# The first layers' hidden product in two halves of banks, the last norm by rows, and the mixer's rates as columns

## The diff under test

Three parts. `ffn_out`: the first two tiles are multiplied into the upper four banks first, then into the lower four, and the wait for the last hidden block stands behind these two tiles. Last layer norm: it stays by token, is scaled by the gain and shift spread over the partitions (loaded ahead), and is stored in three parts; the turns, the column scaling and the parts for a next product are left out. Mixer: the eight rates are columns of the value tile (136 columns), with their biases from the same table as the sink values, evicted by eight additions to the places where they are used; the keys have the last tile to themselves and are evicted three times, twice for the copy across halves; the matmuls for swap and rates, and their signals, are gone.

```diff
-C_BA = 150
-NCOL2 = 151
+NCOL2 = 150
+VCB = P + 8
...
+        OUT_PARTS = [(0, slice(0, D)), (1, slice(0, 512)), (1, slice(512, D))]
...
+        def in_part(w, slot, u):
+
+            return w[:, slot].rearrange("p a b -> p (a b)")[:, 0:DC * VCB if u == 14 else DC * P]
...
-            sp.wait_ge(block_ready, DC * (NORMS + 1))
-            sp.dma_start(out, X[:, :, LAT]).then_inc(out_done, 16)
-            sp.wait_ge(out_done, 16)
+            for n, (tb, some) in enumerate(OUT_PARTS):
+                sp.wait_ge(y_ready, n + 1)
+                sp.dma_start(out[:, tb, some], y_tok[:, tb, some]).then_inc(out_done, 16)
+            sp.wait_ge(out_done, 16 * len(OUT_PARTS))
...
+                nc.gpsimd.tensor_tensor(rows2[:, R_A:R_A + 4], rows2[:, R_A:R_A + 4], rows2[:, R_DT:R_DT + 4], ALU.add)
...
+            pool.wait_ge(sums_taken, group("ff2_in", LAYERS2 - 1, 5) + 2)
+            pool.dma_start(last_rows[:], lnrow[bass.ds(2 * LAYERS2, 1)].rearrange("a p k c -> (a p) k c")
+                           ).then_inc(rows_in, 16)
...
-            def ffn_out(phase, cols, number, after=None):
+            def ffn_out(phase, cols, ready, after=None):
 
                 width = cols.stop - cols.start
+                s0 = PH[phase][0]
+
+                def part(t, blocks):
+                    for ci in range(2):
+                        for m in blocks:
+                            ins = product(ps[:, m, 0:width], ci * DC + m, s0 + t, hid_hi[:, 2 * t + ci, cols],
+                                          hid_lo[:, 2 * t + ci, cols], t == 0 and ci == 0, False)
+                    return ins
+                pe.wait_ge(sums_taken, group(phase, 0, 0))
+                for t in range(2):
+                    wait_tile(s0 + t, 0)
+                    part(t, range(4, DC))
                 pe.wait_ge(sums_taken, group(phase, 0, 2))
-
-                def body(first):
-                    def run(i, u, s, turn):
-                        wait_tile(s, turn)
-                        for ci in range(2):
-                            blk = bass.ds(i * 8 + 2 * (u + first) + ci, 1)
-                            for m in range(DC):
-                                ins = product(ps[:, m, 0:width], ci * DC + m, s, hid_hi[:, blk, cols], hid_lo[:, blk, cols],
-                                              first == 0 and ci == 0, False)
-                        ins.then_inc(tile_used, 1)
-                    return run
+                for t in range(2):
+                    part(t, range(4)).then_inc(tile_used, 1)
+                pe.wait_ge(operand_ready, ready)
+
+                def body(i, u, s, turn):
+                    wait_tile(s, turn)
+                    for ci in range(2):
+                        blk = bass.ds(i * 8 + 2 * (u + 2) + ci, 1)
+                        for m in range(DC):
+                            ins = product(ps[:, m, 0:width], ci * DC + m, s, hid_hi[:, blk, cols], hid_lo[:, blk, cols],
+                                          False, False)
+                    ins.then_inc(tile_used, 1)
...
-                tiles(phase, 0, pe, body(0), 0, 1)
-                tiles(phase, 0, pe, body(1), 1, 8)
-                tiles(phase, 0, pe, body(9), 9, 1)
+                tiles(phase, 0, pe, body, 2, 8)
...
-            pe.wait_ge(operand_ready, 4)
-            ffn_out("ffn_out0", slice(0, TT), 0, lambda c: squares(2, slice(0, TT), [c], SQ, 0))
+            ffn_out("ffn_out0", slice(0, TT), 4, lambda c: squares(2, slice(0, TT), [c], SQ, 0))
...
-                def key_value(i, u, s, turn):
+                def value_rates(i, u, s, turn):
 
                     wait_tile(s, turn)
                     pe.wait_ge(sums_taken, group("w_in", layer, 15))
-                    b = bank("w_in", 16)
-                    for c in range(DC):
-                        product(ps[:, b, 0:T], c, s, l_hi[:, c, :], l_lo[:, c, :], c == 0, c == DC - 1)
+                    hi = w_hi[:, s % SPLIT].rearrange("p a b -> p (a b)")
+                    lo = w_lo[:, raw_slot(s)].rearrange("p a b -> p (a b)")
                     for kb in range(2):
+                        o, tok = ps[:, bank("w_in", 16), kb * VCB:kb * VCB + VCB], slice(kb * P, kb * P + P)
                         for c in range(DC):
-                            tok = slice(kb * P, kb * P + P)
-                            ins = product_rows(ps[:, b, T + kb * P:T + kb * P + P], DC + c, s, l_hi[:, c, tok],
-                                               l_lo[:, c, tok], c == 0, c == DC - 1)
+                            own = slice(c * VCB, c * VCB + VCB)
+                            mm(o, l_hi[:, c, tok], hi[:, own], start=c == 0, stop=False)
+                            mm(o, l_hi[:, c, tok], lo[:, own], start=False, stop=False)
+                            ins = mm(o, l_lo[:, c, tok], hi[:, own], start=False, stop=c == DC - 1)
                     ins.then_inc(tile_used, 1)
-                tiles("w_in", layer, pe, key_value, 16, 1)
-
-                def rates(i, u, s, turn):
+
+                def keys_in(i, u, s, turn):
 
                     wait_tile(s, turn)
                     pe.wait_ge(sums_taken, group("w_in", layer, 16))
-                    o = ps[0:8, bank("w_in", 17), 0:T]
                     for c in range(DC):
-                        w_h, w_l = w_hi[:, s % SPLIT, c, 0:8], w_lo[:, raw_slot(s), c, 0:8]
-                        mm(o, w_h, l_hi[:, c, :], start=c == 0, stop=False)
-                        mm(o, w_h, l_lo[:, c, :], start=False, stop=False)
-                        ins = mm(o, w_l, l_hi[:, c, :], start=False, stop=c == DC - 1)
+                        ins = product(ps[:, bank("w_in", 17), 0:T], c, s, l_hi[:, c, :], l_lo[:, c, :], c == 0, c == DC - 1)
                     ins.then_inc(tile_used, 1)
+                tiles("w_in", layer, pe, value_rates, 16, 1)
                 pe.wait_ge(n_sq, layer + 1)
                 pass_wait()
                 for j in range(4):
                     ins = mm(ps[:, 4 + j, :], ones, NSQ[:, 2 * j:2 * j + 2, :], start=True, stop=True)
                 ins.then_inc(n_sum, 1)
-                tiles("w_in", layer, pe, rates, 17, 1)
+                tiles("w_in", layer, pe, keys_in, 17, 1)
...
-                pe.wait_ge(kc_in, layer + 1)
-                pass_wait()
-                mm(ps[:, 2, 0:T], swap64, kc[:, 0, :], start=True, stop=True).then_inc(kswap_ready, 1)
-                pe.wait_ge(ba_in, layer + 1)
-                pass_wait()
-                for n in range(4):
-                    for half in HALVES:
-                        ins = mm(ps[half, 3, n * 8:n * 8 + 8], ba[:, n * CH:n * CH + CH], ident[0:8, 0:8],
-                                 start=True, stop=True)
-                ins.then_inc(ba_twice, 1)
                 pe.wait_ge(n_var, layer + 1)
-                pe.wait_ge(kswap_taken, layer + 1)
...
-                turned_norm(layer * 3 + 2)
+                if layer < LAYERS2 - 1:
+                    turned_norm(layer * 3 + 2)
...
-                    if u == 15:
+                    if u in (14, 15):
                         n = s + SPLIT
                         act.wait_ge(raw_full[raw_slot(n)], turn * 16 + 16 * (n // 4 + 1))
                         act.wait_ge(tile_used, turn * 4 + n + 1)
-                        nc.scalar.copy(w_hi[:, n % SPLIT, 0:DC, 0:8], raw[:, raw_slot(n), 0:DC, 0:8]).then_inc(hi_done, 1)
+                        nc.scalar.copy(in_part(w_hi, n % SPLIT, u), in_part(raw, raw_slot(n), u)).then_inc(hi_done, 1)
...
-                dve.wait_ge(rstd_ready, n * 2 + 1)
-                ts(x_tok[:, 0], x_tok[:, 0], negmu[:, 0:1], inv_std[:, 0:1], ALU.add, ALU.mult).then_inc(z_ready, 1)
+                if final:
+                    stt(y_tok[:, 0], x_tok[:, 0], negmu[:, 0:1], last_rows[:, 0], ALU.add, ALU.mult)
+                else:
+                    dve.wait_ge(rstd_ready, n * 2 + 1)
+                    ts(x_tok[:, 0], x_tok[:, 0], negmu[:, 0:1], inv_std[:, 0:1], ALU.add, ALU.mult).then_inc(z_ready, 1)
...
+                if final:
+                    dve.wait_ge(rstd_ready, n * 2 + 1)
+                    stt(y_tok[:, 0], y_tok[:, 0], inv_std[:, 0:1], last_rows[:, 1], ALU.mult, ALU.add).then_inc(y_ready, 1)
+                    stt(y_tok[:, 1], x_tok[:, 1], negmu[:, 1:2], last_rows[:, 0], ALU.add, ALU.mult)
+                    dve.drain()
+                    dve.wait_ge(rstd_ready, n * 2 + 2)
+                    for tb, some in OUT_PARTS[1:]:
+                        stt(y_tok[:, tb, some], y_tok[:, tb, some], inv_std[:, 1:2], last_rows[:, 1, some], ALU.mult, ALU.add
+                            ).then_inc(y_ready, 1)
+                    return
                 dve.wait_ge(rstd_ready, n * 2 + 2)
...
                     elif u == 16:
+                        two = ps[:, b, 0:2 * VCB].rearrange("p (a c) -> p a c", c=VCB)
+                        bias = rows2[:, R_VC:R_VC + P].unsqueeze(1).to_broadcast([P, 2, P])
```

(93 more changed lines are left out.)

## The computation

```python
def swiglu(h, w_in, w_out):
    a, g = jnp.split(h @ w_in, 2, axis=-1)
    return (jax.nn.silu(a) * g) @ w_out
...
IN_SPLITS = (A_QK, A_QK, A_V, H_A, H_A, A_V, B_W, B_W, B_W, C_Q, C_KV, C_KV)
...
    proj = x @ w_in + b_in
    (qa, ka, va, beta_raw, a_raw, za, qb, kb, vb, qc, kc, vc) = jnp.split(proj, split_at, axis=-1)
    o_a = gated_deltanet(qa, ka, va, beta_raw, a_raw, za, conv_w, a_log, dt_bias, gdn_norm_g)
    o_b = chunk_relpos_attention(qb, kb, vb, rel_bias)
    o_c = swa_sink_attention(qc, kc, vc, sinks)
...
    for l in range(DEPTH):
        x = layer_norm(alpha * x + 0.5 * swiglu_2(x, w_ff1_in[l], w_ff1_out[l]), ln1_g[l], ln1_b[l])
        mix = hybrid_mixer(x, ...)
        x = layer_norm(alpha * x + mix, ln2_g[l], ln2_b[l])
        x = layer_norm(alpha * x + 0.5 * swiglu_2(x, w_ff2_in[l], w_ff2_out[l]), ln3_g[l], ln3_b[l])
```

## The kernel as it stood

| | before |
| --- | --- |
| time, median of 3 runs | 3080.16 us (3079.98 to 3082.98) |
| profiled execution, its own time | 3075.36 us |
| its span | 3073.6 us |
| TensorE busy, share of the span | 2937.6 us, 96% |
| VectorE busy | 2003.2 us, 65% |
| ScalarE busy | 1263.0 us, 41% |
| mean granted TensorE clock | 0.981 |
| read from memory | 471.26 MB, 154 GB/s over the span |

### One profiled run, no edit

One profiled execution on the slowest core, in us unless ns is written; L12 is line 12 of the kernel. 1 busy time (PEld: TensorE's weight loads), 2 busy tenths in 40 slices (PEclk: granted clock), 3 DMA queues, 4 the chain that ended last, 5 costly groups with the idle time before them and its releaser, 6 DMA issues.

```text
span 3073.6 us, 45052 instructions
## 1 busy us (share of the span) xinstructions
PE 2937.6 (96%) x17768; PEld 2517.2 (82%) x17768; DVE 2003.2 (65%) x2725; ACT 1263.0 (41%) x1450; POOL 24.1 (1%) x33
## 2 busy tenths in 40 slices
PE   8999999999989889999999898999999999999998
PEld 5896887887867678988889787888888898887886
DVE  5755656675657667477557767775677477677765
ACT  5212224222144455344443533654544344425554
POOL 0000000000000000010000000000100000000000
PEclk9999999999999989999999999999999999999999
DMA  7420343444521135455545323555555543234554
GB/s 286 170 91 27 130 151 130 171 165 156 176 76 69 55 137 190 163 193 191 205 165 178 116 92 137 186 187 192 180 189 190 207 163 138 97 138 157 185 191 151
DMA packets 72058, 474.30 MB, mean 154 GB/s; under 512 B 8016, under 2 KB 9200, under 8 KB 20336
## 3 DMA queue, kind: packets, MB, share of 16 engines
q1 hardware_dynamic: 58352, 418.47, 37.8%
q10 hardware_dynamic: 11520, 41.95, 4.2%
q0 software_dynamic: 2048, 11.92, 1.0%
HBM read 471.26 MB, written 1.05 MB: 154 GB/s over the span
## 4 chain that ended last, share of the span: by engine, by line
PE 86%; DVE 7%; ACT 3%; DVEq 2%; issue 1%; DMA 0%; ACTq 0%; SPq 0%
PE ps L462 18%; PE ps L409 11%; PE ps L410 11%; PE ps L411 11%; PE ps L463 9%; PE ps L415 6%; PE ps L416 6%; PE ps L417 6%; DVE w_lo L1762 2%; PE ps L702 1%; ACT w_hi L1259 1%; DVE w_lo L1816 1%; PE ps L669 1%; PE ps L789 1%; PE ps L808 0%
## 5 line engine op out<-in xcount | busy, mean ns | idle before, releaser
L1762 DVE TENSOR_TENSOR w_lo<-raw,w_hi 128x2048 fp32r<-128x2048 f32 x371 | 850.5, 2292 | 529.5 <-ACT w_hi L1259 528.1
L1259 ACT CAST w_hi<-raw 128x2048 fp32r<-128x2048 f32 x369 | 703.9, 1908 | 788.6 <-PE ps L411 435.6
L462 PE MATMUL ps<-l_both,w_hi 128*128 128x512 f32 x2048 | 721.2, 397 | 8.3 <-DVE l_both L2360 4.1
L463 PE MATMUL ps<-l_both,w_lo 128*128 128x256 f32 x2048 | 573.7, 280 | 0.0
L462 PEld LDWEIGHTS ps<-l_both,w_hi 128*128 128x128 f32 x2048 | 387.1, 189 | 101.4 <-issue 9.6
L463 PEld LDWEIGHTS ps<-l_both,w_lo 128*128 128x128 f32 x2048 | 389.0, 190 | 0.0
L409 PE MATMUL ps<-h_both,w_hi 128*128 128x512 f32 (+1 forms) x736 | 286.8, 390 | 16.9 <-DVE h_both L1823 12.3
L410 PE MATMUL ps<-h_both,w_hi 128*128 128x512 f32 (+1 forms) x736 | 282.2, 383 | 0.0
L411 PE MATMUL ps<-h_both,w_lo 128*128 128x512 f32 (+1 forms) x736 | 281.9, 383 | 0.0
L409 PE MATMUL ps<-l_both,w_hi 128*128 128x256 f32 x848 | 250.2, 295 | 7.9 <-DVE ba L2424 2.9
L410 PE MATMUL ps<-l_both,w_hi 128*128 128x256 f32 x848 | 241.8, 285 | 0.0
(11 more groups left out here) (466 smaller groups left out, 5047.8 us busy)
## 6 DMA issues: line engine op xcount, KB each, us to landing
raw<-in_ws SPq DMA_DIRECT2D x396, 1024.0 KB, 4.8
aT<-in_aw ACTq DMA_DIRECT2D x80, 512.0 KB, 3.5
ln_rows<-in_lnrow POOLq DMA_DIRECT2D x4, 1024.0 KB, 7.0
X<-in_xt SPq DMA_DIRECT2D x1, 2048.0 KB, 17.2
dist<-in_ret_dist POOLq DMA_DIRECT2D x1, 2048.0 KB, 14.1
relB<-in_relb POOLq DMA_DIRECT2D x2, 768.0 KB, 5.6
c_rows<-in_crow POOLq DMA_DIRECT2D x1, 1024.0 KB, 8.4
out<-X SPq DMA_DIRECT2D x1, 1024.0 KB, 4.8
```

The costliest lines, as they stand in the source:

```text
L462: mm(o.rearrange("p (a b) -> p a b", b=T), w_hi[:, s % SPLIT, blk], rhs[:, :, c, :], start=c == 0, stop=False)
L463: ins = mm(o[:, 0:T], w_lo[:, raw_slot(s), blk], rhs[:, 0, c, :], start=False, stop=c == DC - 1)
L1259: nc.scalar.copy(w_hi[:, s % SPLIT], raw[:, raw_slot(s)]).then_inc(hi_done, 1)
L1762: tt(w_lo[:, raw_slot(s)], raw[:, raw_slot(s)], w_hi[:, s % SPLIT].bitcast(F32), ALU.subtract).then_inc(lo_done, 1)
```

## Expected

The prediction took TensorE, busy 96% of the span, to bound the kernel. Savings of 9 and 3 us (hidden products), 6 us (mixer) and 6 us (tail) sum to 24 us: 3080 to 3056 us, range 3046 to 3068.

## On the chip

Run time went down by 1.1%.

| | before | after |
| --- | --- | --- |
| time, median | 3080.07 us (3078.76 to 3082.98, 4 runs) | 3045.34 us (3043.41 to 3048.26, 4 runs) |
| span of the profiled execution | 3073.6 us | 3041.9 us |
| TensorE busy | 2937.6 us | 2920.2 us |
| mean granted TensorE clock | 0.981 | 0.983 |

The ratio is 0.9887, 95% interval 0.987 to 0.9904: 34.7 us faster between the medians, 31.7 us between the two profiled executions.

The account below looks back on a forecast made before the run.

Parts of the forecast that it names:

- the hidden products: Second feed-forward products of the first two layers: TensorE's waits for the hidden activations' copy shrink, 9 us and 3 us.
- the mixer: Mixer, per layer: key swap with its wait and 24 rate matmuls go, gate products start behind VectorE; 3 us each, 6 us.
- the tail: After the last matmul: row-wise scaling should issue the last quarter near 3064.5 and end near 3067, 6 us saved.
- the second hidden product: Feed-forward product with half-as-wide matmuls: 24 take 2.9 us, the split comes late, next tile waits for its own; 3 us.
- the base of 3080 us: Whole kernel: the time before the change, from which the 24 us sum was taken to reach 3056 us.
- the first product: First hidden product: the whole 7.7 us wait and some 1.3 us of slow restart go, 9 us.
- The way to slower: Whole kernel: without rests TensorE's mean granted clock of 0.981 falls by 0.01, costing 31 us, giving 3087; slower 0.02.

## Looking back

### Why the forecast had the direction right and the size too small

The forecast was 24 us faster, 3056 us, with 3046 to 3068; measured at first were 3045.34 us, 34.7 us faster. Measured again with more executions, the new kernel took 3048.75 us, inside that range, and the change is worth about 28 us by the ratio (0.9909 of 3075.06 us, interval 0.9894 to 0.9924; 26.3 us between the medians). Its three parts, each built into the old kernel alone, give 15.1, 6.5 and 6.2 us by their ratios, 27.8 us together, and 15.2, 4.1 and 3.3 us by their medians, 22.6 us together. That the parts add up is therefore shown only to some 4 us.

Of the 10.7 us by which the first result went beyond the forecast, the two traces put 2.9 us into the terms of the sum (13.7, 6.6 and 6.6 us for the hidden products, the mixer and the tail, where 12, 6 and 6 were forecast) and 4.8 us into stages that the change leaves alone; the last 3 us are the difference between the profiled executions (31.7 us) and the medians (34.7 us). So two steps failed: a term, the second hidden product, was sized too small, and the base of 3080 us was taken as certain; the second counts for more.

**Main cause.** TensorE, which is busy 96% of the span, no longer rests ahead of the two hidden products (hidden activations times output weights, once in each of the first two layers). This part alone took the kernel from 3076.41 to 3061.25 us (ratio 0.9951, interval 0.9937 to 0.9965), over half of the gain. Half of the output banks are free while the last hidden block is still made, so 48 of the matmuls need not wait for it: they fill the whole wait of 7.7 us in the first product and 2.7 us of the wait of 6.2 us in the second.

**The term that was mis-sized: the second hidden product.** The forecast counted 9 us for the first product and 3 us for the second, whose matmuls are half as wide. The first was nearly right: 9.6 us in the trace. The second gave 4.1 us, the largest miss of a term. The idle time there fell about as reckoned, from 6.25 to 3.56 us, by 2.7 us; what was left out is the slow restart behind a rest, which the forecast had counted for the first product alone. With the waits left in place and filled with idle matmuls, the first product became 1.62 us shorter and the second 1.65 us, so each rest cost that much on top of its length. The new order leaves rests of 1.9 and 1.6 us in the second product; around and behind the first of them (which ended at 1234.0 us with this part alone) the granted clock was 1.00 (lines: start and end of a stretch; us, busy us and count of PE, PEld, DVE, ACT, POOL; granted clock, DMA share, GB/s):

```profile
1233.00:1236.00 3.00, 2.00 (x16) 2.00 (x17) 2.15 (x5) 0.00 (x0) 0.00 (x0) 1.00 0.14 60
1236.00:1239.00 3.00, 3.00 (x27) 3.00 (x26) 0.00 (x0) 0.00 (x0) 0.00 (x0) 1.00 0.00 0
```

The Trainium skill, "TensorE: Matmul & The Clock Gate", section "HAM oscillation — how this bites in real kernels", says that waiting between groups of matmuls lets the clock drop, and that the penalty is the throttled time times the share of clock lost. The trace agrees: 3.7 us at a granted 0.53 are 1.7 us by this, an estimate, and 1.6 us were measured.

Together the hidden products are 13.7 us in the trace, against the 12 us forecast and the 15.1 us timed; the interval of the timing, 10.8 to 19.4 us, holds both readings.

**The mixer: the sum was near; where the clock falls was left out.** 6 us were forecast, 3 us for each layer, and 6.2 us measured by the ratio (interval 2.8 to 9.2 us; 3.3 us between the medians). The traces give 4.8 and 1.8 us. 24 matmuls of the rates went, and the swap with its wait of 1.85 us. But TensorE came earlier to the gate products, which wait for VectorE's normalization and the eviction of the keys, now three instructions: the rest ahead of them grew from 1.5 to 3.3 us. The forecast named this wait. It did not ask where the granted clock falls. Before the change it was 1.00 behind the rest of 1.5 us, and fell behind the later rest, the one for the swapped keys:

```profile
1698.35 0.36 PE L409 MATMUL ps<-l_both,w_hi 128*128 128x256 f32 x1 [1.47 <-DVE ba L2424]
...
1698.30:1701.80 3.50, 3.45 (x29) 3.48 (x30) 2.44 (x2) 3.47 (x3) 0.00 (x0) 1.00 0.79 295
...
1707.18 2.39 PE L1070 MATMUL ps<-qkb 128*128 128x128 f32 x7 [1.84 <-DVE kc L2469]
...
1707.20:1710.60 3.40, 3.40 (x12) 3.04 (x13) 1.58 (x7) 0.22 (x1) 0.00 (x0) 0.51 0.42 173
2583.40:2586.80 3.40, 3.37 (x16) 3.17 (x17) 2.05 (x10) 0.81 (x4) 0.00 (x0) 0.66 0.46 193
```

After the change that rest is gone, and the granted clock was 0.65 in the first layer and 0.50 in the second behind the rest of 3.3 us ahead of the gate products:

```profile
1683.10:1686.50 3.40, 3.40 (x20) 3.40 (x21) 2.14 (x1) 3.33 (x2) 0.00 (x0) 0.65 0.27 113
...
2551.80:2555.20 3.40, 3.40 (x16) 3.40 (x17) 2.14 (x1) 3.33 (x2) 0.00 (x0) 0.50 0.26 111
```

So the slow stretch moved from the scores to the gate products and did not simply come on top. Over the whole gate stage the granted clock was 0.97 before and after in the first layer, and fell from 0.99 to 0.96 in the second, where the stage became 1.9 us longer. The 4.8 and 1.8 us of the two layers also hold differences between executions: the unchanged mixer of the first layer took 323.1 to 325.3 us in the four traces that have it, the changed one 318.0 to 320.4 us in three.

**The tail was right.** 6 us were forecast; with the tail alone the ratio gives 6.5 us (4.1 us between the medians). The last stretch took 96.6 us in the three traces that have this part, against 103.2 to 104.1 us in the four that don't; between the two profiles that is 6.6 us. The last store was expected 7.2 us behind the last matmul and came 6.9 us behind it.

**The step that took the first result out of the range: a fixed base.** The forecast took 3080 us as a fixed base and made its range from the terms alone. 34.7 us less 28 us leave 7 us that no part of the change has. The first comparison rested on four executions a side; four of the old kernel had a median of 3080.07 us, 29 others 3076.41 us and 11 more 3075.06 us, while the new kernel went from 3045.34 to 3048.75 us. Between the two profiles, 4.8 us of the 31.7 us lie in feed-forward input stages that the change leaves alone; the new kernel itself took 748.4 us for these stages in one execution and 758.2 us in another, the old one 753.2 us between them. 1.3 us of the 4.8 us sit at the first such stage, and the kernel with the mixer's part alone, whose hidden products are the old ones, showed them as well, so they are not counted for the hidden product. With a base uncertain by 5 us the range had to be wider. Why executions differ so stays open (last section).

**The way to slower** (a mean granted clock lower by 0.01 once the rests go) did not come: it was 0.981 in the profile before and 0.983 in the one after.

### What to carry to other kernels

A rest of the bound engine can cost more than its length: here 7.7 us of rest cost 9.6 us, with the slow restart behind it. Whether a short rest has such a cost could not be told from its length: behind rests of 1.5 to 1.9 us the clock was full in some places and fell in others. So a rest that is moved or shortened needs a look at the granted clock behind it. Where an accumulation waits for its last operand, look for output banks and operands that are ready and let their share of the product fill the rest. And size a forecast's range by how far executions of one kernel differ as well as by its terms: here that was 13 us between the fastest and slowest of 29.

### What the runs showed of the hardware that was not expected

The same rest was followed by either level of the clock. In the kernel with the new tail alone, whose mixer is the old one, TensorE rested 1.84 us ahead of the scores in both layers of one execution. The stretches behind the two rests, first layer and second:

```profile
1707.60:1711.00 3.40, 3.40 (x12) 3.04 (x13) 1.60 (x7) 0.24 (x1) 0.00 (x0) 0.51 0.42 178
2590.10:2593.50 3.40, 3.40 (x25) 3.30 (x26) 2.07 (x10) 0.83 (x4) 0.00 (x0) 1.00 0.37 157
```

The granted clock was 0.51 and 1.00, for 12 and 25 matmuls. In the four traces with the old mixer, two layers each, it was 0.51 to 0.66 behind this rest five times and 1.00 three times; behind the 3.3 us ahead of the gate products, in three traces with the new mixer, it was 0.50 to 0.67 all six times. What decides in the shorter case was not found.

Whole stages of matmuls ran about 2% slower in some executions than in others, at a granted clock of 1.00 and with TensorE never idle. The same stage (the second feed-forward input product of the last layer), 50 us of it, in the kernel before and in the one after:

```profile
2900.00:2950.00 50.00, 50.00 (x285) 43.36 (x284) 35.50 (x45) 29.39 (x31) 0.00 (x0) 1.00 0.52 183
```

```profile
2880.00:2930.00 50.00, 50.00 (x290) 44.06 (x289) 36.36 (x45) 31.09 (x33) 0.00 (x0) 1.00 0.53 189
```

285 against 290 matmuls in the same 50 us, with TensorE busy throughout as the trace models it. Over the seven traces this stage took 187.4 to 190.9 us, and the first feed-forward input product of the last layer 188.5 to 192.0 us, in no order that follows the edits: the new kernel had 187.8 us for the former in one execution and 190.6 us in another. What sets the pace of such a stage was not found.
